# Reordering the work around the retention heads, the gates and the start of the output projection in a two-layer recurrent decoder step

**Profiler page.** One profiled execution on the slowest core, in us unless ns is written; L12 is line 12 of the kernel. 1 busy time (PEld: TensorE's weight loads), 2 busy tenths in 40 slices (PEclk: granted clock), 3 DMA queues, 4 the chain that ended last, 5 costly groups with the idle time before them and its releaser, 6 DMA issues.

```text
span 2485.5 us, 44462 instructions
## 1 busy us (share of the span) xinstructions
PE 2414.9 (97%) x18881; PEld 2297.4 (92%) x18881; DVE 1342.2 (54%) x1772; ACT 797.4 (32%) x1105; POOL 355.4 (14%) x494
## 2 busy tenths in 40 slices
PE   6999999999989999999999999999999989999999
PEld 6999999999879999999999999989655689999998
DVE  4343434578575444334334445843688866666654
ACT  3222223444433222223222222334444433222222
POOL 1000000123001123000000000000222102444432
PEclk9999999999989999999999999999999999999999
DMA  3333333332214555332333332322444446888974
GB/s 107 89 93 93 96 89 124 99 85 76 71 38 131 162 160 131 100 86 85 93 88 89 110 87 77 91 79 65 153 153 148 145 145 203 290 300 294 297 243 166
DMA packets 444570, 325.19 MB, mean 131 GB/s; under 512 B 14713, under 2 KB 391845, under 8 KB 444301
## 3 DMA queue, kind: packets, MB, share of 16 engines
q1 hardware_dynamic: 427512, 274.90, 37.3%
q0 software_dynamic: 13232, 42.10, 4.7%
q10 hardware_dynamic: 3728, 6.87, 0.8%
HBM read 278.95 MB, written 44.99 MB: 130 GB/s over the span
## 4 chain that ended last, share of the span: by engine, by line
PE 86%; DVE 8%; DMA 2%; ACT 2%; issue 2%; SPq 0%; POOL 0%; DVEq 0%; ACTq 0%; POOLq 0%
PE ps L1955 74%; PE ps L2438 3%; DMA m_c_ring<-in_state_mlstm_C 2%; PE ps L2224 2%; DVE m_qcs L1719 1%; PE ps L2058 1%; PE ps L2366 1%; PE ps L2412 0%; DVE m_acc L1719 0%; PE ps L2019 0%; PE ps L2353 0%; PE ps L2117 0%; ACT m_w_hi L704 0%; DVE m_rstd L1219 0%; DVE m_w_lo L1204 0%
## 5 line engine op out<-in xcount | busy, mean ns | idle before, releaser
L1955 PE MATMUL ps<-m_n_hi,m_w_hi 128*128 128x260 f32 x3808 | 772.4, 284 | 9.0 <-DVE m_w_lo L1204 9.0
L1955 PE MATMUL ps<-m_n_hi,m_w_lo 128*128 128x260 f32 x3808 | 769.0, 284 | 0.0
L1955 PE MATMUL ps<-m_n_lo,m_w_hi 128*128 128x260 f32 x3808 | 767.9, 283 | 0.0
L1204 DVE TENSOR_TENSOR m_w_lo<-m_w_raw,m_w_hi 128x1024 fp32r<-128x1024 f32 (+1 forms) x312 | 409.0, 1311 | 361.2 <-ACT m_w_hi L704 356.0
L1955 PEld LDWEIGHTS ps<-m_n_hi,m_w_hi 128*128 128x128 f32 x3808 | 589.8, 189 | 11.6 <-DVE m_w_lo L1204 5.9
L1955 PEld LDWEIGHTS ps<-m_n_hi,m_w_lo 128*128 128x128 f32 x3808 | 588.9, 189 | 0.0
L1955 PEld LDWEIGHTS ps<-m_n_lo,m_w_hi 128*128 128x128 f32 x3808 | 587.7, 189 | 0.0
L704 ACT ACTIVATE m_w_hi<-m_w_raw 128x1024 fp32r<-128x1024 f32 (+1 forms) x312 | 347.6, 1114 | 232.8 <-PE ps L1955 226.8
L1955 PE MATMUL ps<-m_h_hi,m_w_hi 128*128 128x260 f32 x1408 | 283.9, 283 | 0.0
L1955 PE MATMUL ps<-m_h_hi,m_w_lo 128*128 128x260 f32 x1408 | 283.0, 282 | 0.0
L1955 PE MATMUL ps<-m_h_lo,m_w_hi 128*128 128x260 f32 x1408 | 282.5, 282 | 0.0
(11 more groups left out here) (432 smaller groups left out, 2542.1 us busy)
## 6 DMA issues: line engine op xcount, KB each, us to landing
m_w_raw<-in_ffn_w_gate SPq DMA_DIRECT2D x88, 512.0 KB, 4.0
m_w_raw<-in_ffn_w_up SPq DMA_DIRECT2D x88, 512.0 KB, 3.9
m_w_raw<-in_ffn_w_down SPq DMA_DIRECT2D x64, 704.0 KB, 4.6
m_c_ring<-in_state_mlstm_C SPq DMA_DIRECT2D x128, 256.0 KB, 3.6
m_u_ring<-in_state_mlstm_C SPq DMA_DIRECT2D x128, 256.0 KB, 5.9
out_C_s<-m_u_ring POOLq DMA_DIRECT2D x128, 256.0 KB, 5.6
m_w_raw<-in_ev_w_in SPq DMA_DIRECT2D x32, 512.0 KB, 4.1
m_w_raw<-in_ml_w_in SPq DMA_DIRECT2D x32, 512.0 KB, 4.1
```

Of the source, the lines that this page charges most:

```text
L1204: v.tensor_tensor(w_lo[:, j % 2, 0:kt * P], w_raw[:, j % 2, 0:kt * P], w_hi[:, j % 2, 0:kt * P].bitcast(F32), ALU.subtract).then_inc(S("w_ ...
L1955: last = mm(out[:, t, :], w[:, j % 2, c], r[:, k0 + k, t * HT:(t + 1) * HT], start=start and k == 0 and n == 0, stop=stop and k == kt - 1 ...
```

**Timings so far.**

| what | value |
|---|---|
| median of 3 runs | 2486.47 us (2482.85 to 2487.29) |
| the profiled execution's own time | 2487.29 us |
| span in the profile | 2485.5 us |
| PE busy | 2414.9 us (97%) |
| DVE busy | 1342.2 us (54%) |
| ACT busy | 797.4 us (32%) |
| chain that ended last | PE 86%, DVE 8%, DMA 2%, ACT 2%, issue 2% |

**Reference program.**

```python
def even_mixer(h, pos, S_ret0, S_hg0, w_in, w_out, ret_g, hg_g, lb):
    rq, rk, rv, rg, gq, gf, gi, gg = jnp.split(h @ w_in, splits, axis=-1)
    o_r, S_ret = retention_scan(q, k, v, S_ret0.astype(f32), log_gamma)
    o_r = head_norm(o_r, ret_g, False).reshape(B, T, -1) * jax.nn.silu(rg.astype(f32))
    ...
    o_g, S_hg = hgrn2_scan(qq, kk, logf, vv, S_hg0.astype(f32))
    o_g = head_norm(o_g, hg_g, False).reshape(B, T, -1) * jax.nn.sigmoid(gg.astype(f32))
    y = jnp.concatenate([o_r, o_g], axis=-1).astype(h.dtype) @ w_out

def odd_mixer(...):
    xm, z = jnp.split(h @ w_in, 2, axis=-1)
    xc, conv_new = causal_conv(xm, conv0.astype(xm.dtype), conv_w, conv_b)
    xc = jax.nn.silu(xc)
    gate_in = jnp.concatenate([q, k, v], axis=-1)          # q, k, v: blockwise products of xc, xc, xm
    ig = (gate_in @ w_ig + b_ig).astype(f32)
    lf = jax.nn.log_sigmoid((gate_in @ w_fg + b_fg).astype(f32))
    hc, C, n, m = mlstm_scan(...)                          # the running maximum m enters as exp
    hc = head_norm(hc, norm_g, True).reshape(B, T, M_INNER) + skip.astype(f32) * xc.astype(f32)
    y = (hc * jax.nn.silu(z.astype(f32))).astype(h.dtype) @ w_down
```

**Modification.** The change moves instructions within their streams and alters the waits that go with them; it computes the same.

- Retention heads: VectorE takes the state copy of a head right behind that head's decay products, and the normalisations, gates and low parts move one head forward. ScalarE takes root and high part behind the copies of a head. The state product goes to a free part of bank 3, and the scores of the next head wait for its copy.
- Gates: the projection of unit 18 moves ahead of the sum over groups on TensorE, and on VectorE the gate block moves behind that unit's own product. The scans of units 24 and 25 are joined, and the exponentials move from unit 31 to unit 28.
- Start of the mLSTM heads: `wcol` is computed ahead of the four copies of `conv_o`, TensorE waits for the last of the SiLUs of z and for all of `conv_o` before it begins head 0.
- Start of the output projection: the sum of squares of the last head and the last gather come one unit earlier on TensorE, and on ScalarE the first product of sample 6 comes ahead of two squares.

```diff
--- before.py
+++ after.py
@@ -920,15 +920,6 @@
                         .then_inc(S("r_vt"), 1)
-                if h == 2:
-                    head_high(NH + 1)
-                if h == 3:
-                    head_high(NH + 2)
-                    head_high(NH + 3)
-                if h >= 2:
-                    ret_root(h - 1)
-                if h == 3:
-                    head_high(0)
                 act.wait_ge(S("r_pv"), h + 1)
@@ -938,16 +929,18 @@
                 nc.scalar.activation(rv[:, h, 0:TP], ps[:, 6 + h % 2, :], ACT.Copy).then_inc(S("r_o"), 1)
-                if h == 1:
+                if h == 0:
                     sample_high(1)
-                    head_high(NH)
-                    ret_root(0)
-            head_high(1)
+                if h:
+                    ret_root(h - 1)
+                head_high(NH + h)
             ret_root(NH - 1)
-            sample_root(0)
-            head_high(2)
-            sample_high(0)
-            head_high(3)
+            for t in range(NH):
+                head_high(t)
+                if t == 1:
+                    sample_root(0)
+                if t == 2:
+                    sample_high(0)
             for d in range(KD):
@@ -973,10 +966,6 @@
                     nc.scalar.activation(xc[:, u - 2, :], tmp[u % 2][:, :], ACT.Silu).then_inc(S("o_xc"), 1)
-                if u == 31:
-                    act.wait_ge(S("gt_m"), 1)
-                    nc.scalar.activation(exp_m, exp_m, ACT.Exp).then_inc(S("gt_e"), 1)
-                    nc.scalar.activation(m4[:, 2:5, :], m4[:, 2:5, :], ACT.Exp).then_inc(S("gt_e"), 1)
                 if u >= KM:
@@ -986,6 +975,10 @@
                     nc.scalar.activation(gx4, gx4, ACT.Ln, bias=1.0).then_inc(S("gt_l"), 1)
+                if u == KM + 12:
+                    act.wait_ge(S("gt_m"), 1)
+                    nc.scalar.activation(exp_m, exp_m, ACT.Exp).then_inc(S("gt_e"), 1)
+                    nc.scalar.activation(m4[:, 2:5, :], m4[:, 2:5, :], ACT.Exp).then_inc(S("gt_e"), 1)
             act.wait_ge(S("gt_c"), 1)
@@ -993,6 +986,10 @@
             KS = DH ** -0.5
+            for h in range(NH):
+                last = nc.scalar.activation(wcol[:, :, h], gc[:, :, h], ACT.Exp, bias=nmt[:, h:h + 1])
+            link(last)
+            link(nc.scalar.activation(wcol[:, :, :], wcol[:, :, :], ACT.Copy, scale=KS))
             for i in range(4):
@@ -1075,11 +1072,6 @@
-                if h == 0:
-                    for g in range(NH):
-                        last = nc.scalar.activation(wcol[:, :, g], gc[:, :, g], ACT.Exp, bias=nmt[:, g:g + 1])
-                    link(last)
-                    link(nc.scalar.activation(wcol[:, :, :], wcol[:, :, :], ACT.Copy, scale=KS))
                 for c in range(NC):
@@ -1143,9 +1135,9 @@
             p = NH - 1
+            first_product(p, 6)
             square_h(p, 2)
             square_h(p, 3)
-            first_product(p, 6)
             first_product(p, 7)
@@ -1570,7 +1562,7 @@
                     dve.wait_ge(S("st_p_sent"), 16 * NH)
-                v.tensor_copy(st_out[:, h, :], ps[:, 0, 0:P]).then_inc(S("st_out"), 1)
+                v.tensor_copy(st_out[:, h, :], ps[:, 3, 3 * P:TP]).then_inc(S("st_out"), 1)
@@ -1596,30 +1588,28 @@
                     ret_keys(h + 1)
-                if h:
-                    ret_state(h - 1)
                 if h == 0:
...
                     dve.wait_ge(S("g_nm"), NH)
-                if h == 1:
                     gated(NH)
                     sample_out(1)
-                if h == 2:
+                ret_state(h)
+                if h == 1:
                     gated(NH + 1)
...
                     sample_low(1)
-                if h == 3:
+                if h == 2:
                     gated(NH + 3)
+                    head_low(NH + 1)
                     ret_norm(0)
                     gated(0)
-                    head_low(NH + 1)
-            ret_state(NH - 1)
-            ret_norm(1)
-            gated(1)
-            head_low(NH + 2)
-            head_low(NH + 3)
+                if h == 3:
+                    head_low(NH + 2)
+                    ret_norm(1)
+                    gated(1)
+                    head_low(NH + 3)
             head_low(0)
@@ -1674,6 +1664,10 @@
                     dve.wait_ge(S("r_ev"), 5)
+                dve.wait_ge(S("w_mm"), u0 + u + 1)
+                v.tensor_tensor(two((xm, zz)[u // KM][:, u % KM, :]), pair(u % 4), by_rstd, ALU.mult).then_inc(S("o_ev"), 1)
+                if 1 <= u <= KM:
+                    convolve(u - 1)
                 if u == KM + 2:
@@ -1683,10 +1677,6 @@
                     v.tensor_scalar(two(lf4), pair(3)[0:NH], b4[:, 1:2], None, ALU.add).then_inc(S("gt_f"), 1)
-                dve.wait_ge(S("w_mm"), u0 + u + 1)
-                v.tensor_tensor(two((xm, zz)[u // KM][:, u % KM, :]), pair(u % 4), by_rstd, ALU.mult).then_inc(S("o_ev"), 1)
-                if 1 <= u <= KM:
-                    convolve(u - 1)
                 if u == KM + 8:
@@ -1695,8 +1685,6 @@
                     link(v.tensor_tensor(gg4, gg4, bb, ALU.subtract))
-                if u == KM + 9:
-
                     mm4 = lf4[:, 0:TP]
@@ -2177,6 +2165,7 @@
                         pe.wait_ge(S("r_p"), NC * h)
+                        pe.wait_ge(S("st_out"), NH + h)
                     if h == 0 and c < 2:
@@ -2196,17 +2185,13 @@
                 pe.wait_ge(S("r_kd"), h + 1)
-                if h:
-                    pe.wait_ge(S("st_out"), NH + h)
-                else:
-                    pe.wait_ge(S("es_sd"), 1)
                 for c in range(NC):
-                    last = mm(ps[:, 0, 0:P], r_etok[h % 2][:, c, :], r_vtok[h % 2][:, c, :], start=c == 0, stop=c == NC - 1)
+                    last = mm(ps[:, 3, 3 * P:TP], r_etok[h % 2][:, c, :], r_vtok[h % 2][:, c, :], start=c == 0, stop=c == NC - 1)
                 last.then_inc(S("r_st"), 1)
...
                     mm(ps[:, 6 + (h - 1) % 2, :], ones[:, :], r_sqb[(h - 1) % 2][:, :], start=True, stop=True).then_inc(S("r_ss"), 1)
-            pe.wait_ge(S("st_out"), 2 * NH)
+            pe.wait_ge(S("es_sd"), 1)
             for m in range(12, 16):
@@ -2264,19 +2249,19 @@
             last.then_inc(S("gt_mm"), 1)
+            three(first_unit["in_o"] + KM + 2, 2, KD, 0, n_hi, n_lo, pair(2), True, True)
             pe.wait_ge(S("gt_g8"), 1)
...
             last.then_inc(S("gt_fg"), 1)
-            three(first_unit["in_o"] + KM + 2, 2, KD, 0, n_hi, n_lo, pair(2), True, True)
             pe.wait_ge(S("gt_f"), 1)
...
                     three(first_unit["in_o"] + KM + 4 * i + j, j, KD, 0, n_hi, n_lo, pair(j), True, True)
-            pe.wait_ge(S("o_ev"), 30)
+            pe.wait_ge(S("o_z"), KM)
             pe.wait_ge(S("gt_m"), 1)
@@ -2290,10 +2275,10 @@
             for i in range(4):
-                pe.wait_ge(S("o_ev"), 31 + i // 2)
                 for j in range(4):
...
                 last.then_inc(S("conv_tr"), 1)
+            pe.wait_ge(S("conv_o"), 4)
             pe.wait_ge(S("gt_cc"), 1)
@@ -2331,8 +2316,6 @@
                         pe.wait_ge(*reach("o_h", 4 * p + 2 * t + 2))
-                    if not h and t == 2:
-                        pe.wait_ge(S("conv_o"), 4)
                     if t >= 3:
@@ -2441,13 +2424,13 @@
             pe.wait_ge(*reach("o_yl", 4 * (NH - 1) + NH - 1))
-            for i in range(3):
+            for i in range(2):
                 out_unit(i)
             square_sum(p)
-            for i in range(3, 5):
+            for i in range(2, 4):
                 out_unit(i)
             gather(p, 1)
-            for i in range(5, 8):
+            for i in range(4, 8):
                 out_unit(i)
```

**Predicted.** TensorE was taken to bound the kernel over the whole span, serial VectorE and ScalarE work where the change acts. Terms 8.5 + 1.5 + 2.3 + 3.7 + 0.7 = 16.7 us, shaded to 14, gave 2500 us, range 2490 to 2510.

**Outcome.** Run time went up by 1.1%.

The change makes the kernel slower. The median went from 2486.61 us (2482.85 to 2487.29, 4 runs) to 2513.55 us (2510.49 to 2513.98, 4 runs), a ratio of 1.0113 with a 95% interval of 1.0101 to 1.0126. The direction was forecast; the time lies outside the range of 2490 to 2510 us.

The account below looks back on a forecast made before the run.

Parts of the forecast that it names:

- the mechanism in the retention heads: Retention heads: state copy and head 3's decay stand behind reciprocals of 3.35 us; VectorE blocks on state products and a high part.
- that term: Retention heads: 8.5 us more idle VectorE before the output projection resumes, plus 1.5 us for half clock after TensorE's waits.
- the gates: Gate matmuls: the wait of 0.82 us becomes two, about 3.1 us, with no projection left to hide the copies; plus 2.3.
- Start of the mLSTM heads: Before head 0: SiLU wait, exponentials with table load and copies in front; 4.8 us later, about 1.1 comes back; plus 3.7.
- Output projection of layer 1: Earlier sum of squares waits some 6 us, but a wait of 5.4 us for weights follows anyway; plus 0.7 us.
- Shading the sum: Whole kernel: the sum of 16.7 us was shaded to 14, as such sums in series overlap.

**Why the prediction was right in direction and too small.**

The kernel went from 2486.6 to 2513.6 us, 1.13% slower; slower was forecast, with 2500 us.

**The main cause.** New waits in two places, where one engine's instructions were put ahead of what another needed: 14.4 of the 27.3 us came around the retention heads, and 13.2 between the gates of layer 1 and the first mLSTM head. Of the 13.2 us, 4.8 are the later start of that head, 2.5 a wait behind the joined scans, 2.2 longer waits at the gates and some 3 slow clock. Around the retention heads the new order made VectorE wait. Between the scores of head 0 and the resumed output projection it is busy 44.4 us before and 44.8 us after, in stretches of 50.9 and 65.3 us: 6.6 us of idle time became 20.6. In the trace of after, 10.6 us of it are waits at the copy of a head's state, which VectorE now takes up before TensorE has made the state, and 4.7 us (before 0.8) are waits for high parts (the first part of a number split in two), which ScalarE now makes behind a gate, two copies and a root. With the reordering of the retention heads alone the kernel took 2502.4 us against 2486.9 (ratio 1.0067, 1.0048 to 1.0085), and the stretch lengthened by 14.3 us. With only the state copies moved it lengthened by 6.8 us, with 7.2 us of waits at the copies; with only roots, norms and gates moved, by 11.8 us, with a wait of 9.6 us that the full change does not have. So both moves cost time, and their shares of the 14.4 us stay open.

**Right: the mechanism in the retention heads.** That the state copy stands behind a reciprocal, that head 3 waits for a norm put ahead of it, and that VectorE blocks on the state products and on high parts, all appear as forecast. The scores of head 1 were forecast 5.1 us later and start 5.1 us later, counted from the scores of head 0. A single move undid little: with the copy of head 0 put ahead of that reciprocal, the stretch lost 3.7 of its 14.3 us, since the products with the decay wait for the same VectorE work.

**Wrong: the size of that term.** The forecast had 8.5 us more of idle VectorE and 1.5 us of half clock, 10 us together, and the stretch measured 14.4, with VectorE idle 14.0 us more. (It also read about 4 us of idle VectorE from 671 us on in the kernel before, where the trace has 5.7.) The step that failed was to count each slow stretch of TensorE as a small extra instead of following what it does to VectorE. TensorE waits 4.94 us, runs the scores of head 1 at half clock (4.47 us instead of 2.32), and VectorE, fed by them, waits 3.4 us in three pieces (before, its waits at these products were 4.1 us over all heads, so they did not grow in sum). Later TensorE waits 5.14 us for a root and runs the values of head 3 in 4.60 instead of 2.32 us, and VectorE waits 5.85 us for the state of that head. With only the state copies moved and the norms left in place, that last wait was 2.48 us. In the two places the slow matmuls come to 4.4 us (2.15 and 2.28), where 1.5 had been forecast; that this is what lengthened VectorE's waits is read from the order of the rows, and no run took the clock alone.

**Right in the waits, wrong in the sum: the gates.** The two waits were forecast as 3.1 us and are 1.51 and 1.55 us, instead of one of 0.82. Behind them in the full change the next three units (tiles of a projection, 5.77 us each on TensorE at full clock) took 18.94 us, 17.54 with the gate block alone, a slow stretch of 1.4 us; the forecast had slow clock only for the retention heads. The units behind a later wait for ScalarE's logarithms lost another 1.5 us, in both kernels.

**Wrong: the scans were left out.** The forecast looked at the exponentials moved from unit 31 to 28, and those do stay off the path (the next unit begins 0.1 us late). It passed over the two scans joined in one unit: with what goes with them they hold VectorE for 6.3 us, longer than the 5.77 us of a unit on TensorE, and the weight copy behind them is late. TensorE waits 2.47 us, and the three units behind it take 17.57 us instead of 17.3. This step was a term put at nothing. With gate order, scans and exponentials alone the kernel took 2493.1 us, a ratio of 1.0033 (1.0019 to 1.0048), and its trace lost 7.0 us between the gates and head 0, where 2.3 us had been forecast for all of it.

**Start of the mLSTM heads.** The first matmul of head 0 was forecast 4.8 us later, and came 4.8 us later with this part alone. The forecast had 1.1 us of it come back further on, 3.7 us in all. Instead 2.0 us more were lost by the first scores, as TensorE, after its wait of 3.29 us, did the first 32 matmuls in 8.98 us instead of 7.03, at a mean granted clock of 0.81 instead of 1.00. From there to the scores of head 3 the traces of all kernels with changes took 186.7 to 188.6 us, whether they had this part or not, so nothing is seen to come back. This part alone gave 2492.9 us, a ratio of 1.0028 (1.0014 to 1.0041).

**Output projection of layer 1.** Forecast was a loss of 0.7 us; from the scores of head 3 to the long block it took 85.5 us against 86.9, and 87.0 to 88.0 in the six kernels that keep the old order, so in the trace it gained. The forecast wait of some 6 us for the squares is there (6.18 us), in place of the wait of 5.41 us for weights. The reciprocal of the last norm, from which both traces count 22.6 us to the last wait of this stage, comes 1.4 us earlier; the first product of sample 6, now ahead of two squares, begins 0.6 us earlier counted from the scores of head 3. This part was not run alone, so the rest of the 1.4 us stays open.

**Shading the sum.** The terms gave 16.7 us and were cut to 14 because waits in series overlap. No overlap shows in the traces: the retention stretch lost 14.3 us alone and 14.4 in the full change, and from the gates to head 0 the two parts lost 7.0 and 4.8 us alone and 13.2 together. In the times, the three parts that were run alone add up to 1.28% (0.67, 0.33 and 0.28), and all four together measured 1.13%, a difference that the intervals do not tell from none. Without the cut and with the 2.5 us at the scans the centre would have been about 2506 us. Most of what is left goes with slow clock, 8.4 us where 1.5 had been forecast; this is added up from the traces and was not tested by itself.

**The half clock.** The same 18881 matmuls kept TensorE busy 8.4 us longer. The next rows cover the unit behind the wait for ScalarE's logarithms, a wait of 2.3 us which both kernels have. Before, the granted clock was at full speed there, 1.00; after, it was at the lower level for a part, with a mean of 0.78 (columns: window, its length, busy time and count of PE, PEld, DVE, ACT and POOL, granted clock, DMA share, GB/s):

```profile
1671.00:1677.00 6.00, 6.00 (x51) 6.00 (x51) 1.71 (x3) 1.59 (x2) 0.00 (x0) 1.00 0.50 139
```

```profile
1690.00:1697.70 7.70, 7.61 (x51) 7.61 (x52) 1.93 (x4) 1.67 (x3) 0.00 (x0) 0.78 0.48 136
```

The same wait was followed by full clock in one trace and by 1.5 us of loss in the other, so a wait has no fixed price. One kernel also differs from itself: eleven executions of the kernel before took 2482.3 to 2489.6 us, with a mean granted clock of 0.991 in the fastest and 0.988 in the slowest. The Trainium skill, page "TensorE: Matmul & The Clock Gate", section "Part 1: The HAM clock gate", says that the number of slow matmuls at the start of one and the same kernel changes from run to run; the clocks of 0.991 and 0.988 for one kernel agree with that over a whole execution.

**What to carry to other kernels.**

When instructions are moved within an in-order stream, add up for each engine what it does between two things that others wait for, and compare that with the time the others take meanwhile: a block of 6.3 us in a unit of 5.77 shows up at once. A consumer placed right behind the start of its producer turns the other engine's latency into idle time (10.6 us at the copies here); one head behind, in the kernel before, the same copies waited for nothing. Add to every new wait of TensorE the work that follows at half clock, and follow it to the engine that is fed by it; give that part a range and not a price.

**What was not expected of the hardware.**

After a wait of 2.3 us that all kernels of this study share, the next units ran at full clock in some and lost 1.5 us in others: the nine units from there on took 52.17 us before and with the start of the mLSTM heads alone, 52.15 and 52.13 us in the two kernels with half of the retention edits, and 53.70 and 53.50 us in two others whose code there is also unchanged (all retention edits, without and with the early copy of head 0). Whether this goes by the execution or by what ran ahead stays open, as each kernel has one trace; either way a difference of some 1.5 us at such a place says nothing of the edit there. The stretch of the last feed-forward block shows it too: its 3024 matmuls took 364.9 us in four of the eight profiled executions and 363.4 in the other four.

ScalarE's table load took 1.28 us each time, and its next activation began 0.02 us behind it (1733.72 and 1735.02 us in the trace of before). The Trainium skill, page "ScalarE: Activation LUTs", section "What ACT_TABLE_LOAD costs", has about 1283 ns for the load, which agrees, and about 1380 ns more for draining at each switch, which does not show as a gap in this trace; here the measurement decides.
